# Uneven shares of the prompt over eight cores, and values one round behind in the second layer

## The edit

The prompt is divided unevenly: the first core keeps 120 tokens, the second 62, the others 55 each; every core computes 128 rows in the token stages (120 prompt and 8 sample tokens) and a core hands out the last ones of its share. With it the widths go from 326 to 318 and from 200 to 190; the last width of 128 stays, and the rows of the token stages go from 72 to 128. Layer 1 attends in two blocks of 64 queries, the first partly virtual, instead of one: 8 groups instead of 5. In layer 1 a round multiplies the values of the group before, and the gates' blocks are spread by a list. The last core stores all 128 keys and values.

```diff
-OWN = SEQ // NCORES
-FAR = 126
-NEAR = 128
-T = FAR + NEAR + OWN + DEC_T
-TOK = OWN + DEC_T
-OFF1 = (0, FAR)
-OFF2 = (FAR, T - 128)
+TOK = P
+OWN = TOK - DEC_T
+SHARE = 55
+ENDS = (OWN, OWN + SHARE + 7) + tuple(OWN + 7 + SHARE * (i + 2) for i in range(NCORES - 2))
+N2MAX = WIN - 1 + SHARE + DEC_T
+T = WIN + N2MAX
+OFF1 = (0, T - N2MAX)
+OFF2 = (T - N2MAX, T - TOK)
+VIRTUAL = 10
...
-    blocks = range((3, 1)[l])
+    blocks = range((3, 2)[l])
...
-GATES_PER_HALF = (1, 2)
+GATES_BY_HALF = ([1] * 22, [2, 2, 2, 0, 2, 0, 2, 2, 2, 0, 2, 0, 2, 0, 2, 2])
...
+                if l == L - 1:
+                    for i, (before, after) in enumerate(steps):
+                        if i == 0:
+                            some_gates(before)
+                            scores(1)
+                            rotate(4, n2)
+                        else:
+                            if i + 1 < len(steps):
+                                scores(i + 1)
+                            some_gates(before)
+                        turn_probs(i)
+                        if i > 0:
+                            values_late(i - 1)
+                        some_gates(after)
+                    values_late(len(steps) - 1)
+                    some_gates(rest)
...
```

More of the change, by code:

```diff
@@ L38 @@
 SEQ = 512
-OWN = SEQ // NCORES
 DEC_T = 8
 POOL_STATE = 15
-FAR = 126
-NEAR = 128
-T = FAR + NEAR + OWN + DEC_T
-TOK = OWN + DEC_T
-OFF1 = (0, FAR)
-OFF2 = (FAR, T - 128)
+TOK = P
+OWN = TOK - DEC_T
+SHARE = 55
+ENDS = (OWN, OWN + SHARE + 7) + tuple(OWN + 7 + SHARE * (i + 2) for i in range(NCORES - 2))
+assert ENDS[-1] == SEQ
+N2MAX = WIN - 1 + SHARE + DEC_T
[3 more added lines that the diff above has]
+VIRTUAL = 10
 N_GATE = 3 * KC
@@ L133 @@
 NPAR = P_SINK_S + 1
-XB = 2 * POOL_STATE + NEAR + OWN + DEC_T
+XB = 2 * POOL_STATE + N2MAX
 def build(nc, w8, w6, x0, mem0, cst_d, par_d, rows_d, mks_d, mvs_d, kcs_d, vcs_d, sps_d, vc_old_d,
@@ L153, in build @@
         small = sb("small", [64])
-        N2MAX = NEAR + OWN + DEC_T
         HID, ROW = (FC * T * 4 + 31) // 32 * 32, (2 * T * 4 + 31) // 32 * 32
@@ L177, in build @@
         mem = at("mem", [KC, N_MEM], F32, 2 * HID + 2 * ROW)
-        gu = [at(f"gu{i}", [2, N2MAX], F32, 2 * HID + 2 * ROW + 8 * N2MAX * i) for i in range(2)]
+        gu = [at(f"gu{i}", [2, N2MAX], F32, 2 * HID + 2 * ROW + (8 * N2MAX + 31) // 32 * 32 * i) for i in range(2)]
         lnsum, rstd = sb("lnsum", [T]), sb("rstd", [T])
@@ L190, in build @@
         mgs = at("mgs", [KC, 2, N2MAX], F32R, 0)
-        mg_part = [at(f"mg_part{i}", [3, N2MAX], F32, 2 * MG + 3 * N2MAX * 4 * i) for i in range(2)]
-        assert 2 * MG + 6 * N2MAX * 4 <= used_up
-        kbuf, vT = at("kbuf", [T]), at("vT", [T + 2])
+        mg_part = [at(f"mg_part{i}", [3, N2MAX], F32, 2 * MG + (12 * N2MAX + 31) // 32 * 32 * i) for i in range(2)]
+        assert 2 * MG + 24 * N2MAX + 64 <= used_up
+        kbuf, vT = at("kbuf", [5 * 64]), at("vT", [5 * 64 + DEC_T])
         kcs = at("kcs", [WIN + DEC_T])
         v_tok, v_new, vcs = at("v_tok", [5, P]), at("v_new", [P]), at("vcs", [2, P])
-        xq, xq_s = at("xq", [2, N2MAX]), at("xq_s", [2, 32])
+        xq, xq_s = at("xq", [2, VIRTUAL + N2MAX]), at("xq_s", [2, 32])
         xb = at("xb", [2, XB])
         mks, mvs = at("mks", [2, N_MEM]), at("mvs", [2, N_MEM])
+        gates_at = placed[0]
         gates = at("gates", [N_GATE, N2MAX])
@@ L203, in build @@
         yh, yl = at("yh", [KC, N2MAX], F32R), at("yl", [KC, N2MAX], F32R)
-        gates_at = y_at - 2 * (N2MAX + 16) * 4 - 2 * N2MAX * 4 - N_GATE * N2MAX * 4
         gates_tok = at("gates_tok", [3, D], F32, gates_at)
@@ L211, in build @@
         part_tok, merged_tok = at("part_tok", [3, 2 * P], F32, 2 * MG), at("merged_tok", [2, 2 * P], F32, 2 * MG + 24 * P)
-        y_tok = at("y_tok", [D], F32, used_up - 4 * D)
-        assert 2 * MG + 40 * P <= used_up - 4 * D
+        y_tok = at("y_tok", [D], F32, y_at + 8 * D + 64)
+        assert 2 * MG + 40 * P <= used_up
         unused = at("unused", [2, KC // 2, 2 * P], F32, y_at)
@@ L217, in build @@
         ht = at("ht", [FC, 2, TOK], F32R, 0)
-        gate_tok, h_tok = at("gate_tok", [2, P], F32, 2 * MG), at("h_tok", [2, P], F32, 2 * MG + 8 * P)
+        assert FC * 2 * TOK * 4 <= used_up + 4 * D
+        gate_tok, h_tok = (at(name, [2, P], F32, used_up + 4 * D + 8 * P * i) for i, name in enumerate(("gate_tok", "h_tok")))
         norm_rows = [at(f"norm_rows{i}", [2, D], F32, used_up + 8 * D * i) for i in range(2)]
@@ L280, in blocks2 @@
         def blocks2(l):
-            return (3, 1)[l]
+            return (3, 2)[l]
         def skip2(l):
@@ L287, in pad @@
         def pad(l):
-            return 2 if l == 0 else 0
+            return 64 * (blocks2(l) + 2) - (width1(l) - DEC_T)
         def lo_ready(n):
@@ L348, in out_parts @@
             kind, b, kv = GROUPS[l][i]
-            n, at0 = y0(l) + prompt2(l), y0(l) + skip2(l)
+            n, at0 = y0(l) + prompt2(l), y0(l) + skip2(l) + b * 64
+            first = -skip2(l) if b == 0 else 0
             if kind == "swa":
                 rows = slice(kv * HD, kv * HD + HD)
-                return (rows, slice(2, 6), slice(at0 + b * 64, at0 + b * 64 + 64)), (rows, 256, 4)
+                return (rows, slice(2, 6), slice(at0 + first, at0 + 64)), (rows, 256, 4, first)
             if kind == "swa_sample":
-                return (slice(0, P), slice(2, 6), slice(n, n + DEC_T)), (slice(0, P), 32, 4)
+                return (slice(0, P), slice(2, 6), slice(n, n + DEC_T)), (slice(0, P), 32, 4, 0)
             if kind == "cross":
-                return (slice(0, P), slice(6, 8), slice(at0 + b * 64, at0 + b * 64 + 64)), (slice(0, P), 128, 2)
-            return (slice(0, P), slice(6, 8), slice(n, n + DEC_T)), (slice(0, P), 16, 2)
+                return (slice(0, P), slice(6, 8), slice(at0 + first, at0 + 64)), (slice(0, P), 128, 2, first)
+            return (slice(0, P), slice(6, 8), slice(n, n + DEC_T)), (slice(0, P), 16, 2, 0)
         def o_bank(l, i):
@@ L369, in gate_steps @@
         def gate_steps(l):
-            g, per = 0, GATES_PER_HALF[l]
-            steps = []
+            g, steps = 0, []
             for i in range(len(GROUPS[l])):
-                steps.append((list(range(g, g + per)), list(range(g + per, g + 2 * per))))
-                g += 2 * per
+                halves = []
+                for per in GATES_BY_HALF[l][2 * i:2 * i + 2]:
+                    halves.append(list(range(g, g + per)))
+                    g += per
+                steps.append(halves)
             return steps, list(range(g, N_GATE))
@@ L383, in store @@
             def store(l):
-                own, n2 = pad(l) + width1(l) - DEC_T - OWN, prompt2(l)
+                own, n2 = pad(l) + width1(l) - DEC_T - WIN, prompt2(l)
                 sp.wait_ge(mem_kv, 4 * (l + 1))
@@ L394, in store @@
                 sp.wait_ge(v_raw, l + 1)
-                sp.dma_start(v_out[l], vT[:, own:own + OWN]).then_inc(stored, 16)
+                sp.dma_start(v_out[l], vT[:, own:own + WIN]).then_inc(stored, 16)
                 with nc.allow_non_contiguous_dma(reason="8 new tokens"):
-                    sp.dma_start(vs_new_out[l], vT[:, own + OWN:own + OWN + DEC_T]).then_inc(stored, 16)
+                    sp.dma_start(vs_new_out[l], vT[:, own + WIN:own + WIN + DEC_T]).then_inc(stored, 16)
                 sp.dma_start(vs_old_out[l], vc_old_d[l]).then_inc(stored, 16)
                 sp.wait_ge(rope_done, 5 * l + 1)
-                sp.dma_start(k_out[l], kbuf[:, own:own + OWN]).then_inc(stored, 16)
+                sp.dma_start(k_out[l], kbuf[:, own:own + WIN]).then_inc(stored, 16)
                 sp.dma_start(ks_out[l, :, 0:WIN - DEC_T], kcs[:, DEC_T:WIN]).then_inc(stored, 16)
@@ L769, in mix @@
                     act.wait_ge(blk_done, AT["xq", l, c] + 1)
-                    nc.scalar.activation(xq[:, c, 0:n2], b[:, n2:2 * n2], ACT.Copy, scale=HD ** -0.5).then_inc(half_copied, 1)
+                    nc.scalar.activation(xq[:, c, VIRTUAL:VIRTUAL + n2], b[:, n2:2 * n2], ACT.Copy, scale=HD ** -0.5).then_inc(half_copied, 1)
                     prep_after(AT["xq", l, c])
@@ L838, in take_out @@
                     act.wait_ge(pv_done, GROUP_NO[l, i] + 1)
-                    (rows, chunks, cols), (src_rows, n, k) = out_parts(l, i)
-                    src = bank[o_bank(l, i)][src_rows, 0:n].rearrange("p (c t) -> p c t", c=k)
+                    (rows, chunks, cols), (src_rows, n, k, first) = out_parts(l, i)
+                    src = bank[o_bank(l, i)][src_rows, 0:n].rearrange("p (c t) -> p c t", c=k)[:, :, first:]
                     nc.scalar.activation(yh[rows, chunks, cols], src, ACT.Copy).then_inc(y_hi, 1)
@@ L846, in take_pool, with take_out_late @@
                                          scale=par[:, l, P_SCALE + c:P_SCALE + c + 1]).then_inc(y_hi, 1)
+                def take_out_late(i):
+                    if i == MIX_AFTER + 1:
+                        take_pool(1)
```

(99 more changed lines are left out.)

## The program it belongs to

```python
def _layer(x, start, ...):
    x = _layer_norm(ALPHA * x + 0.5 * _swiglu(x, ffn1...), ln1_g, ln1_b)       # 1024 -> 2816 -> 1024
    xp, q, k, v, xq, gates = jnp.split(x @ w_in, SPLITS, axis=-1)
    y_pool = _pool_branch(xp, pool_prefix, ...)          # means of windows 2, 4, 8, 16
    y_swa = _swa_prompt(rope(q), rope(k), v, attn_sink)  # each token sees the last 128
    y_x = _cross_attention(xq, mem_k, mem_v)             # 256 memory tokens
    g = jax.nn.sigmoid(gates)                            # 3 x 1024
    merged = g0 * (y_pool @ w_br_pool) + g1 * (y_swa @ w_br_swa) + g2 * (y_x @ w_br_cross)
    x = _layer_norm(ALPHA * x + merged @ w_o, ln2_g, ln2_b)
    return _layer_norm(ALPHA * x + 0.5 * _swiglu(x, ffn2...), ln3_g, ln3_b)
```

## The kernel as it stood

| what | value |
|---|---|
| time, median of 3 runs | 1019.94 us (1019.31 to 1020.73) |
| the profiled execution's own time | 1015.55 us |
| its span, slowest core | 1014.0 us (the cores: 1011.8 to 1014.0) |
| TensorE matmul busy | 952.7 us, 94% |
| VectorE busy | 702.4 us, 69% |
| ScalarE busy | 568.9 us, 56% |
| chain that ended last | TensorE 82%, VectorE 6%, issue 4%, ScalarE 3%, DMA 2% |
| mean granted TensorE clock | 0.975 |
| HBM read | 201.78 MB |

### Profiler output for the unedited kernel

How to read it: one execution, slowest core, us unless ns; L and a number is a source line. 1 busy time by engine, 2 the same in 40 slices (tenths; PEclk the granted TensorE clock), 3 DMA queues, 4 the chain that set the end, 5 groups by cost and what they waited for, 6 DMA issues and landing times.

```text
span 1014.0 us, 20435 instructions; the slowest of 8 cores (1011.8 to 1014.0 us)
## 1 busy us (share of the span) xinstructions
PE 952.7 (94%) x6702; PEld 927.5 (91%) x6702; DVE 702.4 (69%) x1084; ACT 568.9 (56%) x993; POOL 106.3 (10%) x136
## 2 busy tenths in 40 slices
PE   6999999999899999969999989999999989869995
PEld 5999999999888899969999979999999979868995
DVE  4544444454787677877777677777777887878885
ACT  4434343324556665546566456665656577667774
POOL 0000000012460000250000032000022600000000
PEclk9999999999999999979999999999999899979998
DMA  9854444443565447537766864676876689969993
GB/s 280 298 153 141 157 137 141 139 147 92 188 190 167 143 130 200 183 89 228 226 226 209 238 219 146 224 230 206 244 214 199 210 270 223 302 219 317 340 307 104
DMA packets 61047, 204.79 MB, mean 202 GB/s; under 512 B 9552, under 2 KB 9936, under 8 KB 60544
## 3 DMA queue, kind: packets, MB, share of 16 engines
q1 hardware_dynamic: 60944, 203.48, 64.7%
HBM read 201.78 MB, written 1.80 MB: 201 GB/s over the span
## 4 chain that ended last, share of the span: by engine, by line
PE 82%; DVE 6%; issue 4%; ACT 3%; DVEq 2%; DMA 2%; SPq 0%; ACTq 0%
PE psum L1420 27%; PE psum L1410 12%; PE psum L1411 12%; PE psum L1412 12%; PE psum L1422 11%; DVE wl L911 2%; ACT wh L529 2%; PE psum L1419 2%; PE psum L1749 1%; DMA x<-in_x 1%; DVE x L1161 1%; PE psum L1734 1%; DMA raw<-in_w 1%; PE psum L1701 1%; DVEq L915 1%
## 5 line engine op out<-in xcount | busy, mean ns | idle before, releaser
L911 DVE TENSOR_TENSOR wl<-raw,wh 128x1024 fp32r<-128x1024 f32 (+2 forms) x380 | 458.4, 1214 | 170.1 <-ACT wh L529 164.0
L529 ACT ACTIVATE wh<-raw 128x1024 fp32r<-128x1024 f32 (+2 forms) x380 | 389.8, 1034 | 153.8 <-PE psum L1412 93.7
L1420 PE MATMUL psum<-xs,wh 128*128 128x400 f32 (+3 forms) x1040 | 314.0, 370 | 13.1 <-DVE xs L1155 11.0
L1422 PE MATMUL psum<-xs,wl 128*128 128x200 f32 (+3 forms) x910 | 233.0, 256 | 0.0
L1420 PEld LDWEIGHTS psum<-xs,wh 128*128 128x128 f32 x1040 | 193.2, 193 | 18.9 <-issue 18.5
L1422 PEld LDWEIGHTS psum<-xs,wl 128*128 128x128 f32 x910 | 177.6, 195 | 0.1
L1410 PE MATMUL psum<-xs,wh 128*128 128x326 f32 x368 | 117.6, 319 | 11.5 <-DVE xs L1374 9.6
L1411 PE MATMUL psum<-xs,wh 128*128 128x326 f32 x368 | 117.3, 319 | 0.0
L1412 PE MATMUL psum<-xs,wl 128*128 128x326 f32 x368 | 116.7, 317 | 0.0
L1420 PE MATMUL psum<-hs,wh 128*128 128x400 f32 x352 | 104.0, 366 | 0.0
L1422 PE MATMUL psum<-hs,wl 128*128 128x200 f32 x336 | 85.3, 254 | 0.0
(11 more groups left out here) (227 smaller groups left out, 1546.6 us busy)
## 6 DMA issues: line engine op xcount, KB each, us to landing
raw<-in_w SPq DMA_DIRECT2D x347, 512.0 KB, 4.6
raw<-in_w SPq DMA_DIRECT2D x32, 384.0 KB, 4.1
cst<-in_cst SPq DMA_DIRECT2D x1, 1363.0 KB, 18.7
x<-in_x SPq DMA_DIRECT2D x4, 326.0 KB, 7.0
norm_rows<-in_rows SPq DMA_DIRECT2D x2, 576.0 KB
mem<-in_mem SPq DMA_DIRECT2D x1, 1024.0 KB, 16.5
raw<-in_w SPq DMA_DIRECT2D x2, 256.0 KB, 4.4
mks<-in_mks SPq DMA_DIRECT2D x2, 256.0 KB, 3.5
```

The source lines that it names most:

```text
L529: nc.scalar.activation(wh[:, slot(b), first:cols], raw[:, b % NR, first:cols], ACT.Copy).then_inc(w_hi, 1)
L911: nc.vector.tensor_tensor(wl[:, slot(b), part], raw[:, b % NR, part], wh[:, slot(b), part].bitcast(F32), ALU.subtract).then_inc(w_lo, 1)
L1420: out = nc.tensor.matmul(both, w[0], v, start=first, stop=last)
L1422: out = nc.tensor.matmul(bank[b][:, 0:n], w[1], v[:, 0, :], start=False, stop=False)
```

## Timing with the edit

Change in run time: +1.1%.

The changed kernel takes 1030.27 us (median of 4 runs, 1029.45 to 1033.06); the kernel before took 1019.62 us beside it (4 runs, 1019.27 to 1020.73). The ratio is 1.0111, 95% interval 1.0091 to 1.0131: slower by 1.1%, where 1011.1 us had been forecast.

A forecast was written before the change was run, and what follows sets the result against it. TensorE was taken to bound the wide feed-forward and mixing stages, so the spacing of its matmuls counts. 1019.9 - 18.3 + 8.5 + 4 - 3 = 1011.1 us, between 1006.5 and 1016; faster by over 0.2% at 0.91.

The forecast's parts named there:

- The narrower widths save 18.3 us: Wide feed-forwards and layer 0's mixing: fewer columns save 5.3, 9.5 and 3 us, plus half a microsecond from the norms.
- The first feed-forward: Layer 0's first wide stage: 1,584 matmuls, 8 columns less at 2.4 GHz, 3.3 ns each, saving 5.3 us.
- The paired streams: Two feed-forwards and layer 0's mixing: ten columns less give 9 ns a tile, saving 9.5 us and 3 us.
- The second block costs 8.5 us: Layer 1's attention: one more cross group and two more window groups add 8.5 us, priced by TensorE's work.
- Multiplying the values one round late hides the softmax chain, and is worth nothing by itself: Layer 1's attention: values one round late hide the softmax chain; given no time of its own.
- The way to the other side: Layer 1's eight short rounds: VectorE and ScalarE fall behind, TensorE waits 2 us each, 1027 us; slower by over 0.2% had 0.04.
- 128 rows instead of 72 in the token stages cost 4 us: Token stages: wider transposes and evictions, and norm rows growing from 0.58 to 1.02 MB each, add 4 us.
- 3 us come back in the merge of the branches: Merge stage, DMA engines 0.99 busy: a longer attention stage lets weights run ahead, giving 3 us back.

## Review

### Why the prediction was wrong

The main cause of the measured outcome is the place of one step in layer 1's attention (the stretch from the sample's cross scores to the merge of the branches). The change puts ScalarE's exponentials of the next group first in its round. They wait for VectorE's maximum, and VectorE's weight rests, division and next maximum wait in turn for the weight roundings that stand behind the exponentials: a round takes 8.07 us, where TensorE has 5.8 us of work. With only the exponentials put back behind the roundings, the same kernel took 1018.43 us against 1016.85 us for the kernel before (ratio 1.0011 instead of 1.0111), and the stretch 70.0 us instead of 82.6 on the median core. With the division moved directly behind the maximum instead, one link of the ring taken out, the ratio was 1.0060; with the changed order alone, put into the kernel before, it was 1.0076.

That explains the 1.1% lost. That nothing was gained even without it (1.0011, where 0.991 was forecast) has other causes: the widths saved less, the second block cost more than its price, and nothing came back in the merge.

The Trainium skill, in the table that opens "TensorE: Matmul & The Clock Gate", says that ScalarE and VectorE take their instructions strictly first in, first out. The trace agrees: a gate product finished at 842.4 us was read at 849.24, while ScalarE sat idle for 3.20 us ahead of an exponential that stood before it in the program.

Point by point:

- **The narrower widths save 18.3 us.** The direction holds, the size was too large: 14.7 us on core 4, 12.6 on the median core. The first feed-forward, priced at 8 columns of 2.4 GHz for each of 1,584 matmuls, was to give 5.3 us. It gave 5.8 on core 4 (238.5 to 232.7 us, from its unbroken stream to the norm behind it), but core 4 was the slowest there before; on the median core the norm behind it begins 3.2 us earlier. The paired streams (for each tile one matmul of 2n columns and one of n), priced at 9 ns a tile, gave less: a feed-forward went from 159.4 to 156.0 us, 6.4 ns for each of its 528 tiles, and layer 0's mixing with the norm ahead of it gave 1.6 us on core 4 instead of 3. The 9 ns came from a straight line between n = 200 and n = 128; between 200 and 190 the slope is flatter (0.5 to 0.6 ns a column, not 0.9).
- **The second block costs 8.5 us.** This is the step that failed. It counted TensorE's work alone, as if ScalarE and VectorE stayed hidden behind it, and the stretch grew by 24.5 us. In 63 us of it VectorE waited 22.1 us for ScalarE's roundings and ScalarE 16.0 us for VectorE. Of the growth 12.6 us is the place of the exponentials, by the run that puts them back. The other 11.9 us is the block itself: with the narrow widths, the 128 rows, only one block and the order of the kernel before, the stretch took 58.1 us on the median core. As work alone the price was near: 9.2 us, read on cores at full clock.
- **Multiplying the values one round late hides the softmax chain, and is worth nothing by itself.** It was not nothing, in either direction. With the exponentials behind the roundings, multiplying the values in their own round cost 2% (ratio 1.0212 against 1.0011), so values one round late do hide the chain. As changed, with the exponentials ahead, the order gave back half of that (1.0111); with a single block, as in the kernel before, it was a loss (1.0076).
- **The way to the other side.** The prediction named it: ScalarE and VectorE, which also split the weights, fall behind in the short rounds, TensorE waits 2 us in each, 1027 us. The wait was of that size (8.07 against 5.8 us), but slower than before had been given a chance of only 4%. The diff showed it: the order of ScalarE's queue was there to be written down as a ring (a closed chain of instructions, each waiting for the one before), one round long. And the engines do not fall behind by work: VectorE is busy for 53 of 82 us. They wait for each other.
- **128 rows instead of 72 in the token stages cost 4 us.** 2.3 us on core 4 and 2.1 on the median core from the turning of the normed rows on; the direction stands, the size was too large.
- **3 us come back in the merge of the branches.** Nothing came: 38.18 and 38.80 us on core 4, 38.3 and 38.2 on the median core. The DMA share of 0.99 there was read as room to gain, but at a share of 0.93 the stretch is as long, and with the values in their own round it is 37.8 us at 0.79. What holds it otherwise was not tried.
- **The clock was left out.** In the changed kernel the granted clock is 0.90 over the attention, and 0.50 for 8 us behind a wait of 3.90 us: transposes of 0.82 us took 1.46 and values of 1.45 took 2.82. TensorE's wait is so paid a second time. Against the run with the exponentials put back, TensorE was idle for 7.4 us more and busy for 4.9 us more with the same 538 matmuls.

The two profiled executions lie 17.5 us apart (1015.55 and 1033.06), the medians 10.7. On core 4 the four differences by stage add up to 12.7 us, on the median core to 14: right in kind, and too large by 2 to 3 us in sum.

### What to carry to other kernels

When steps of a loop are shifted against one another, write the ring for every pair of engines: which instruction of a queue waits for the other engine, and what stands behind it. Put an instruction that waits for another engine behind the work that does not; here one such move in one queue was worth 1% of the whole kernel. Price a shorter round not by the busiest engine's work but by the longest ring through it, and read the granted clock behind TensorE's waits: here they cost 7.4 us themselves and 4.9 us more by the clock. Judge an order of steps with the number of groups it will run with: the same order lost 0.8% with one block and beat the old one by 1% with two.

### What the runs showed of the hardware that was not expected

After a wait of 3.90 us in a stretch where TensorE had been busy for 6.37 of 10 us, the granted clock was 0.50 for 8 us, 1.2 GHz instead of 2.4, though TensorE was busy for 7.73 us of those. For the same 538 matmuls of layer 1's attention the granted clock was 0.98 on the median core with the exponentials put back (TensorE idle for 5.0 us), 0.90 in the changed kernel (12.5 us) and 0.88 with the values multiplied in their own round (16.3 us, in waits of some 2.7 us a round). What makes the clock fall was not tested by itself.

Ten columns less in a paired stream (380 and 190 instead of 400 and 200) gave 5 ns a pair in layer 0's mixing (293 to 288) and 6.4 ns in a feed-forward, where 30 columns at 2.4 GHz would be 12.5 ns.

A stationary operand of 128 instead of 72 columns left the spacing of matmuls over 256 columns as it was, 0.12 us, though its load takes about 190 ns instead of 141; the last feed-forward and its norms grew by only 2.1 us on the median core.
